# Sums of squares for the first norm: four tiles moved from ScalarE and VectorE to GpSimd

## The chip, the cores and the metric

One core of a Trainium2 chip runs the whole program in a single launch. The metric is the time on the device in microseconds (us). The kernel before takes 2427.35 us, the median of three runs.

## The reference

A two-layer encoder is applied to two groups of tokens with shared weights. With 16 meta tokens put ahead of each, the groups have 528 and 272 tokens, 800 in all; the model width is 1024 and the hidden width of each feed-forward network 2816. Each layer does:

```
h = h + 0.5 * swiglu(rms_norm(h, g1))     # first network of the layer
h = h + mixer(rms_norm(h, gm))            # windowed attention and pooling, or a 2-D DFT
h = h + 0.5 * swiglu(rms_norm(h, g2))     # second network
rms_norm(x, g) = x * rsqrt(mean(x*x) + eps) * g
swiglu(x) = (silu(x @ w_gate) * (x @ w_up)) @ w_down
```

The change touches only `mean(x*x)` of the very first norm, for which `h` is the input itself.

## The kernel before, in words

`h` lies in SBUF with the 1024 channels on partitions, as eight tiles of 128 channels by 800 tokens (fp32). Every fp32 product is made as three products of halves: an operand is split into a high part (ScalarE rounds it) and a low part (VectorE subtracts the high part from the original), and TensorE adds hi\*hi, hi\*lo and lo\*hi. Weights come in quarters of 128 x 512 from HBM into a ring of six places (`raw`), issued by SyncE in one fixed order; ScalarE makes `w_hi` (L871) and either VectorE makes `w_lo` (L1279), or ScalarE writes minus the weight (L870) and GpSimd issues a DMA that adds the weight to it (L759).

The order of each engine's work is written out by hand, and semaphores tie the engines together. The start of the first network goes like this:

- SyncE loads the tiles of `h` in the order 0, 2, 4, 6, 1, 3, 5, 7 (L641), with the first weights between them.
- ScalarE makes `xf_hi`, the high part of each tile times its gain, as three instructions of 392, 136 and 256 columns (L914). VectorE makes `xf_lo` from `h` and `xf_hi`, again three instructions for a tile (L1324). After its second and its sixth tile VectorE makes one `w_lo` (L1279).
- TensorE runs 40 instructions to warm up (L2203), then waits for the first `w_lo` and does the four weight units of the first hidden tile (`plain_unit(0)`, L2069), 24 matmuls each.
- In the meantime ScalarE squares the eight tiles (L897, then L902) and VectorE adds them up in `sum_sq_x` (L1310), seven adds. In VectorE's order the difference of the token halves (`t1_sum`, L1334) stands behind the second of them; in ScalarE's order the weights of the next units stand between squares four and five.
- After the four units TensorE waits for the last add and makes the sum over partitions (`statistics`, L2000). VectorE takes the variance (L1403), GpSimd the power -1/2 (L741), VectorE spreads it on a diagonal (L1411), and TensorE broadcasts it (L2010) after the first unit of the second hidden tile. Then follow the three other units of that tile and the Strassen products of the third (L2050 to L2052).

The fourth network (`ffn(3)`) has the same order of work at its start, with 384 in place of 392 columns. GpSimd has nothing to do between two small fills near the start and its first DMA (L759). The squares go to three buffers in turn and the semaphores count squares (`sq_done`) and adds (`sum_done`) whichever engine makes them.

Of the kernel before, what the change touches and what calls it, by code (L numbers as in the profile page):

```python
# [292 lines left out]
TILES = ((0, 2, 4, 6, 1, 3, 5, 7),) + (tuple(range(KD)),) * (N_FFN - 1)  # L293
EARLY = (1, 2)

WARM_UP = 20

SUMS = ("T1", "T2", "T3", "N4")
N_FORM = KD + len(SUMS)
# [70 lines left out]
def build(nc, x, gains, sinks, ident_in, alibi_in, alibi_end_in, sink_end_in, edges_in, pool_w_in,  # L370
# [6 lines left out]
    def sb(name, shape, dt=f32):  # L377
        return ctx.enter_context(nc.sbuf_tensor(name, shape, dt))
# [8 lines left out]
    def sem(name):  # L387
        return ctx.enter_context(nc.semaphore(name))
# [5 lines left out]
    h = sb("h", [P, KD, T])  # L394
# [110 lines left out]
    h_in = [sem(f"h_in{k}") for k in range(KD)]  # L505
# [35 lines left out]
    sq_done = sem("sq_done")  # L541
    sum_done = sem("sum_done")
# [18 lines left out]
    def norm_of(stage):  # L561
        return NORMS.index(stage)

    def sums_of(i, n):

        return (squares_x[n % 3], sum_sq_x) if NORMS[i] in NORM_FFN else (square_g, sum_sq_g)

    def norm_of_ffn(f):
        return NORMS.index(("ffn1_0", "ffn2_0", "ffn1_1", "ffn2_1")[f])
# [158 lines left out]
    def _(pool):  # L728
# [3 lines left out]
        def power(i):  # L732

            pool.wait_ge(var_done, i + 1)
            if i == norm_of("mix_1"):
                for s, (rows, at) in enumerate(FT):
                    c = slice(0, 5) if s == 0 else slice(5, 8)
                    last = nc.gpsimd.tensor_tensor(rstd_tok[0:rows, c], var[0:rows, c],
                                                   minus_half[0:rows, c], ALU.pow)
            else:  # L740
                last = nc.gpsimd.tensor_tensor(rstd_tok[0:100, :], var[0:100, :],  # L741
                                               minus_half[0:100, :], ALU.pow)
            last.then_inc(rstd_tok_done, 1)
# [9 lines left out]
        def low_parts(a, b):  # L753

            for n in range(a, b):
                if n in LOW_AT:
                    u = W_UNITS[n]
                    pool.wait_ge(negative_done, NEGATIVE_AT[n])
                    pool.dma_start(w_lo[:, n % NS, 0:u.cols], source(LOADS[u.of[u.kind]].what),  # L759
                                   accum_op=ALU.add).then_inc(low_made[n % NS], 16)  # L760

        def network(f, name):
            first = GU[f][0] + (6 if f in EARLY else 8)
            low_parts(GU[f][0], first)
            power(norm_of(name))
            low_parts(first, DN[f][0])

        network(0, "ffn1_0")

        pool.wait_ge(unit_done, WIN[0])  # L770
# [80 lines left out]
    def _(act):  # L851
# [21 lines left out]
        def weights_to(k, limit=N_UNITS):  # L873

            while made[0] < N_UNITS and HI_ORDER[made[0]] < limit and due(HI_ORDER[made[0]]) <= k + HI_AHEAD:
                weight_hi(HI_ORDER[made[0]])
                made[0] += 1
# [13 lines left out]
        def squares(i, n, m):  # L891

            square, sum_sq = sums_of(i, n)
            if n == 0:
                if i:
                    act.wait_ge(stat_done, i)
                A.activation(sum_sq[:, :], h[:, m, :], ACT.Square).then_inc(sq_done, 1)  # L897
            else:
                ahead = 3 if NORMS[i] in NORM_FFN else 1
                if n > ahead:  # L900
                    act.wait_ge(sum_done, 7 * i + n - ahead)
                A.activation(square[:, :], h[:, m, :], ACT.Square).then_inc(sq_done, 1)  # L902
# [15 lines left out]
        def t1_gain(f):  # L918

            i, C, at = norm_of_ffn(f), FFN_COLS[f], FORM_AT["T1"]  # L920
            act.wait_ge(form_added, added_at(f, "T1"))
            for k in range(KP):
                last = A.activation(xf32[:, at, k, 0:C], xf32[:, at, k, 0:C], ACT.Copy,
                                    scale=gain[:, i * KD + 2 * k:i * KD + 2 * k + 1])
            last.then_inc(t1_gained, 1)
# [26 lines left out]
        def late_squares(f, n0, n1):  # L952

            if f not in EARLY:
                for n in range(n0, n1):
                    squares(norm_of_ffn(f), n, TILES[f][n])

        def silu(J):
            W, g = 2 * FFN_COLS[J // FF_TILES], gate[J % FF_TILES % 2]
            act.wait_ge(scaled, SCALED_AT[J])  # L960
            A.activation(g[:, 0:W], g[:, 0:W], ACT.Silu).then_inc(silu_done, 1)
# [21 lines left out]
        def lead(f):  # L983

            n0, n1, J = GU[f][0], GU[f][1], f * FF_TILES
            early = f in EARLY
            weights_to(n0)
            if early:
                t1_gain(f)
                weights_to(n0 + 1)  # L990
                form_high(f, "T1")
                weights_to(n0 + 2)
                form_high(f, "T2")
                weights_to(n0 + 3)
                form_high(f, "T3")
            else:
                late_squares(f, 0, 4)
                weights_to(n0 + 1)
                late_squares(f, 4, KD)
                t1_gain(f)  # L1000
                weights_to(n0 + 2)
                form_high(f, "T1")
                weights_to(n0 + 3)
                form_high(f, "T2")

            weights_to(n1)
            if early:
                silu(J)
            weights_to(n1 + 1)
            if early:  # L1010
                act_form_high(J, "B11")
            else:
                silu(J)
            weights_to(n1 + 2)
            if early:
                act_form_high(J, "T1")
            else:
                form_high(f, "T3")
                act_form_high(J, "B11")
            weights_to(n1 + 3)  # L1020
            form_high(f, "N4")
            if not early:
                act_form_high(J, "T1")
# [227 lines left out]
    def _(dve):  # L1251
# [137 lines left out]
        def late_squares(f, n0, n1):  # L1389
            if f not in EARLY:  # L1390
                for n in range(n0, n1):
                    add_square(norm_of_ffn(f), n)
# [47 lines left out]
        def ffn(f, norm_before, norm_after):  # L1440
# [103 lines left out]
            def lead():  # L1544

                n0, n1, J = GU[f][0], GU[f][1], f * FF_TILES
                early = f in EARLY
                weights_to(n0)
                if early:
                    t1_sum(f)  # L1550
                    weights_to(n0 + 1)
                    t2_sum(f)
                    variance(norm_before)
                    weights_to(n0 + 2)
                    diagonal(norm_before)
                    form_low(f, "T1")
                    weights_to(n0 + 3)
                    less_t2(f, "T3")
                    spread(norm_before)
                else:  # L1560
                    late_squares(f, 0, 3)
                    t1_sum(f)
                    late_squares(f, 3, 6)
                    weights_to(n0 + 1)
                    late_squares(f, 6, KD)
                    weights_to(n0 + 2)
                    variance(norm_before)
                    t2_sum(f)
                    weights_to(n0 + 3)
                    diagonal(norm_before)  # L1570
                    form_low(f, "T1")

                weights_to(n1)
                if early:
                    plain_gate(0, J)
                else:
                    less_t2(f, "N4")
                weights_to(n1 + 1)
                if early:
                    less_t2(f, "N4")  # L1580
                    product(0, J)
                else:
                    spread(norm_before)
                    plain_gate(0, J)
                weights_to(n1 + 2)
                if early:
                    act_sum(0, J, "T1")
                    form_low(f, "T2")
                    act_form_low(0, "B11")
                else:  # L1590
                    less_t2(f, "T3")
                    product(0, J)
                    act_sum(0, J, "T1")
                weights_to(n1 + 3)
                if early:
                    form_low(f, "T3")
                else:
                    form_low(f, "T2")
                    act_form_low(0, "B11")
# [153 lines left out]
            for m in range(KD):  # L1753
                n = DN[f][m]
# [6 lines left out]
            n = DN[f][KD - 1] + 2  # L1761
# [188 lines left out]
    def _(pe):  # L1950
# [250 lines left out]
        pe.wait_ge(setup_done, 2)  # L2201
        for n in range(WARM_UP):
            M.matmul(banks[:, 7, 0:P], ones[:, :], ones[:, :], start=True, stop=True)  # L2203
# [335 lines left out]
```

## Time and profile before

| what | before |
|---|---|
| median of 3 runs (lowest, highest) | 2427.35 us (2427.19, 2429.03) |
| the profiled execution's own time | 2430.05 us |
| its span, first to last instruction | 2428.2 us |
| mean granted clock of TensorE | 0.992 |
| TensorE busy | 98% of the span |
| VectorE, ScalarE, GpSimd busy | 73%, 52%, 16% |

Times in rows are counted in us from the start of the span. A row of a timeline gives start, duration, engine, line, operation, tiles and, in brackets, the idle time before it and what ended it; instructions of one line that follow each other are merged, with their count. PE is TensorE, DVE VectorE, ACT ScalarE, POOL GpSimd, SP SyncE. A duration holds any time in which the instruction stood issued and could not go on.

### The profile page before, as it was taken

The numbers are of one execution on the slowest core, as the hardware profiler recorded it, in microseconds if no ns is written. First come the engines' busy times: TensorE is split into PE (matmuls) and PEld (weight loads), VectorE is DVE, ScalarE is ACT, GpSimd is POOL, SyncE is SP. The second block draws the span as 40 slices with busy tenths as digits, with TensorE's granted clock in tenths as the row PEclk, the third lists the DMA queues.
The fourth block names the chain that finished last, engine by engine and source line by source line (L and its number), as shares of the span: only waits on it lengthen the run. The fifth ranks groups of instructions, "written<-read, shape, count | busy, mean of one in ns | idle before, by whom it ended". The sixth has DMA issues, their size and how long they took to land.

```text
span 2428.2 us, 37340 instructions
## 1 busy us (share of the span) xinstructions
PE 2384.9 (98%) x13356; PEld 2331.9 (96%) x13356; DVE 1765.5 (73%) x3268; ACT 1264.3 (52%) x2384; POOL 394.4 (16%) x450
## 2 busy tenths in 40 slices
PE   8999999999899999999999999999999999999998
PEld 8999999999579999999999999999999899999997
DVE  7878877653745778778666877877655888887864
ACT  7555555531645555655545555555543565555552
POOL 1111111106001111111101111111102311111110
PEclk9999999999999999999999999999999999999999
DMA  5555555422004455555534555555421555555552
GB/s 153 120 123 123 125 123 122 113 91 74 18 25 98 92 122 122 122 122 122 120 87 98 122 122 122 122 120 120 105 71 42 127 120 124 123 122 125 128 115 72
DMA packets 142455, 261.88 MB, mean 108 GB/s; under 512 B 16193, under 2 KB 25793, under 8 KB 142145
## 3 DMA queue, kind: packets, MB, share of 16 engines
q1 hardware_dynamic: 89856, 164.06, 23.9%
q0 software_dynamic: 52416, 95.44, 23.5%
q8 instruction: 108, 1.77, 0.3%
q14 instruction: 75, 0.61, 0.1%
HBM read 256.30 MB, written 3.15 MB: 107 GB/s over the span
## 4 chain that ended last, share of the span: by engine, by line
PE 92%; DVE 3%; issue 2%; ACT 2%; DMA 1%; POOL 0%; SPq 0%; DVEq 0%; POOLq 0%; ACTq 0%
PE banks L2051 16%; PE banks L2052 16%; PE banks L2050 16%; PE banks L1964 13%; PE banks L2123 7%; PE banks L2124 7%; PE banks L2125 7%; PE banks L2069 5%; PE banks L1957 3%; PE banks L2258 1%; ACT xf_hi L914 0%; PE banks L2236 0%; PE banks L2000 0%; PE banks L2224 0%; DVE xf_lo L1324 0%
## 5 line engine op out<-in xcount | busy, mean ns | idle before, releaser
L2051 PE MATMUL banks<-xf_lo,w_hi 128*128 128x400 f32 (+2 forms) x2240 | 766.9, 342 | 0.0
L2050 PE MATMUL banks<-xf_hi,w_hi 128*128 128x400 f32 (+2 forms) x2240 | 764.6, 341 | 2.0 <-ACT p L1072 1.7
L2052 PE MATMUL banks<-xf_hi,w_lo 128*128 128x400 f32 (+2 forms) x2240 | 765.0, 342 | 0.0
L759 POOL DMA_DIRECT2D w_lo<-gate_up_dram x268 | 232.1, 869 | 1350.2 <-ACT w_lo L870 1343.9
L871 ACT ACTIVATE w_hi<-w_sum 128x512 fp32r<-128x512 f32 x464 | 286.0, 626 | 273.2 <-DVE w_sum L1263 130.9
L2050 PEld LDWEIGHTS banks<-xf_hi,w_hi 128*128 128x128 f32 x2240 | 420.1, 188 | 3.4 <-issue 3.4
L2052 PEld LDWEIGHTS banks<-xf_hi,w_lo 128*128 128x128 f32 x2240 | 422.4, 189 | 0.0
L2051 PEld LDWEIGHTS banks<-xf_lo,w_hi 128*128 128x128 f32 x2240 | 420.4, 188 | 0.0
L870 ACT ACTIVATE w_lo<-raw 128x512 fp32r<-128x512 f32 x364 | 228.3, 627 | 233.5 <-PE banks L2052 113.1
L1279 DVE TENSOR_TENSOR w_lo<-w_sum,w_hi 128x512 fp32r<-128x512 f32 x464 | 319.3, 688 | 9.5 <-ACT w_hi L871 9.5
L871 ACT ACTIVATE w_hi<-raw 128x512 fp32r<-128x512 f32 (+2 forms) x460 | 275.3, 603 | 72.4 <-PE banks L1964 72.4
L2123 PE MATMUL banks<-act_hi,w_hi 128*128 128x400 f32 (+2 forms) x896 | 306.5, 342 | 1.6 <-issue 1.6
L2124 PE MATMUL banks<-act_lo,w_hi 128*128 128x400 f32 (+2 forms) x896 | 305.1, 340 | 0.0
L2125 PE MATMUL banks<-act_hi,w_lo 128*128 128x400 f32 (+2 forms) x896 | 305.0, 340 | 0.0
L1529 DVE SCALAR_TENSOR_TENSOR h<-banks,h 128x400 f32<-128x400 f32 (+4 forms) x624 | 249.7, 447 | 21.2 <-PE banks L2125 20.2
L2123 PEld LDWEIGHTS banks<-act_hi,w_hi 128*128 128x128 f32 x896 | 168.2, 188 | 6.3 <-issue 4.4
L2124 PEld LDWEIGHTS banks<-act_lo,w_hi 128*128 128x128 f32 x896 | 168.2, 188 | 0.0
L2125 PEld LDWEIGHTS banks<-act_hi,w_lo 128*128 128x128 f32 x896 | 168.2, 188 | 0.0
L1504 DVE TENSOR_TENSOR act_lo<-act,act_hi 128x400 fp32r<-128x400 f32 (+2 forms) x192 | 119.7, 631 | 40.4 <-ACT act_hi L980 40.4
L759 POOL DMA_DIRECT2D w_lo<-down_dram x96 | 83.3, 867 | 384.8 <-ACT w_lo L870 384.8
L1263 DVE TENSOR_TENSOR w_sum<-raw 128x512 f32<-128x512 f32 x112 | 77.0, 687 | 84.4 <-PE banks L2052 84.3
L1086 ACT ACTIVATE up<-banks 128x400 f32<-128x400 f32 (+2 forms) x80 | 40.0, 500 | 168.3 <-PE banks L2052 168.3
(223 smaller groups left out, 3543.8 us busy)
## 6 DMA issues: line engine op xcount, KB each, us to landing
raw<-gate_up_dram SPq DMA_DIRECT2D x352, 256.0 KB, 5.1
w_lo<-gate_up_dram POOLq DMA_DIRECT2D x268, 256.0 KB, 5.9
raw<-down_dram SPq DMA_DIRECT2D x128, 256.0 KB, 4.7
w_lo<-down_dram POOLq DMA_DIRECT2D x96, 256.0 KB, 6.4
raw<-down_rest_dram SPq DMA_DIRECT2D x64, 192.0 KB, 2.4
raw<-w_in_dram SPq DMA_DIRECT2D x20, 256.0 KB, 3.2
raw<-w_fourier_dram SPq DMA_DIRECT2D x8, 576.0 KB, 3.8
raw<-w_out_dram SPq DMA_DIRECT2D x16, 256.0 KB, 3.3
```

Source lines behind the costliest of these rows:

```text
L759: pool.dma_start(w_lo[:, n % NS, 0:u.cols], source(LOADS[u.of[u.kind]].what), accum_op=ALU.add).then_inc(low_made[n % NS], 16)
L870: A.activation(w_lo[:, n % NS, 0:u.cols], source, ACT.Copy, scale=-1.0).then_inc(negative_done, 1)
L871: A.activation(w_hi_of(n), source, ACT.Copy).then_inc(w_hi_done, 1)
L1279: V.tensor_tensor(w_lo_of(n), source, as32(w_hi_of(n)), ALU.subtract).then_inc(w_ready, 1)
L1529: last = V.scalar_tensor_tensor(h[:, m, t:t + n], banks[:, bank, c0:c0 + n], 0.5, h[:, m, t:t + n], ALU.mult, ALU.add)
L1964: ins = M.matmul(banks[:, bank + half, 0:cols], a, b[:, half * cols:(half + 1) * cols], start=first and j == 0, stop=last and j == 2)
L2050: M.matmul(out, a_hi, b_hi, start=fresh and k == 0, stop=False, skip_group_check=True)
L2051: M.matmul(out, a_hi, b_lo, start=False, stop=False, skip_group_check=True)
L2052: ins = M.matmul(out, a_lo, b_hi, start=False, stop=k == KP - 1, skip_group_check=True)
L2123: M.matmul(out, a_hi, b_hi, start=fresh and k == 0, stop=False, skip_group_check=True)
L2124: M.matmul(out, a_hi, b_lo, start=False, stop=False, skip_group_check=True)
L2125: ins = M.matmul(out, a_lo, b_hi, start=False, stop=k == 1, skip_group_check=True)
```

## The change

In the first network the squares of the first four tiles of `h` (tiles 0, 2, 4, 6) and the three adds that join them are made by GpSimd, ahead of everything else that it does for that network, each as soon as the tile has landed. ScalarE squares only the other four; before the first of these it waits for GpSimd's three adds. VectorE makes four adds in place of seven, and two of them now stand ahead of `t1_sum` and two behind it.

```diff
+POOL_SQUARES = 4
@@ GpSimd, ahead of network(0, "ffn1_0")
+        for n in range(POOL_SQUARES):
+            m = TILES[0][n]
+            square, sum_sq = sums_of(0, n)
+            pool.wait_ge(h_in[m], 16)
+            nc.gpsimd.tensor_tensor(square[:, :] if n else sum_sq[:, :], h[:, m, :], h[:, m, :], ALU.mult)\
+                .then_inc(sq_done, 1)
+            if n:
+                pool.wait_ge(sq_done, n + 1)
+                if n > 1:
+                    pool.wait_ge(sum_done, n - 1)
+                nc.gpsimd.tensor_tensor(sum_sq[:, :], sum_sq[:, :], square[:, :], ALU.add).then_inc(sum_done, 1)
@@ ScalarE, squares(i, n, m)
+                if i == norm_of("ffn1_0") and n == POOL_SQUARES:
+                    act.wait_ge(sum_done, POOL_SQUARES - 1)
@@ ScalarE, lead(f)
-                late_squares(f, 0, 4)
+                late_squares(f, POOL_SQUARES if f == 0 else 0, 4)
@@ VectorE, lead()
-                    late_squares(f, 0, 3)
+                    late_squares(f, POOL_SQUARES if f == 0 else 0, 6 if f == 0 else 3)
                     t1_sum(f)
-                    late_squares(f, 3, 6)
+                    if f:
+                        late_squares(f, 3, 6)
```

## Rows read from the trace of the kernel before

**Rows 1.** TensorE's timeline in the first network.
```profile
10.94 0.62 PE L2069 MATMUL banks<-xf_hi,w_hi 128*128 128x392 f32 x2 [3.26 <-DVE w_lo L1279]
...
16.87 0.52 PE L2069 MATMUL banks<-xf_hi,w_hi 128*128 128x392 f32 x2
...
31.61 2.18 PE L2000 MATMUL banks<-ones,sum_sq_x 128*100 128x1 f32 x16 [1.80 <-DVE sum_sq_x L1310]
...
54.65 0.34 PE L2050 MATMUL banks<-xf_hi,w_hi 128*128 128x392 f32 x1
```
**Rows 2.** Stretches: from:to, length, busy us (instructions) of each engine, granted clock, DMA.
```profile
11.90:15.40 3.50, 3.50 (x13) 3.49 (x12) 3.50 (x10) 3.50 (x10) 0.00 (x0) 0.51 1.05 398
...
32.40:39.20 6.80, 6.80 (x26) 6.80 (x26) 5.38 (x12) 3.81 (x4) 3.10 (x3) 0.50 0.63 115
...
692.90:697.60 4.70, 4.70 (x14) 4.66 (x15) 3.70 (x4) 3.17 (x5) 0.00 (x0) 0.50 0.00 0
...
1926.60:1928.80 2.20, 2.20 (x22) 2.19 (x22) 0.00 (x0) 2.20 (x4) 0.64 (x1) 1.00 0.41 72
```
**Rows 3.** VectorE's timeline from its first instruction to the last add.
```profile
7.78 2.50 DVE L1324 SCALAR_TENSOR_TENSOR xf_lo<-h,gain,xf_hi 128x392 fp32r<-128x392 f32 x6 [7.78 <-ACT xf_hi L914]
10.19 0.69 DVE L1279 TENSOR_TENSOR w_lo<-raw,w_hi 128x512 fp32r<-128x512 f32 x1
11.18 4.93 DVE L1324 SCALAR_TENSOR_TENSOR xf_lo<-h,gain,xf_hi 128x392 fp32r<-128x392 f32 x12 [0.29 <-ACT xf_hi L914]
...
24.41 1.86 DVE L1334 TENSOR_TENSOR xf<-h 128x544 f32<-128x544 f32 x2
26.18 5.37 DVE L1310 TENSOR_TENSOR sum_sq_x<-sum_sq_x,square_x 128x800 f32<-128x800 f32 x5
```
**Rows 4.** ScalarE's timeline: the first square.
```profile
20.76 0.86 ACT L897 ACTIVATE sum_sq_x<-h 128x800 f32<-128x800 f32 x1
```
**Rows 5.** GpSimd's and its queue's timeline: first DMA, and the first power.
```profile
19.41 1.05 POOL L759 DMA_DIRECT2D w_lo<-gate_up_dram  x1 [18.43 <-ACT w_lo L870]
...
34.07 1.71 POOL L741 TENSOR_TENSOR rstd_tok<-var,minus_half 100x8 f32<-100x8 f32 x1 [1.17 <-DVE var L1403]
...
L741 POOLq MODIFY_POOL_CONFIG  x2: 359/359/359, 32.6 to 32.6; - x2
```
**Rows 6.** GpSimd's timeline in the pooling mixer, VectorE idle or on other operands.
```profile
573.64 1.57 POOL L781 TENSOR_TENSOR pool_a<-u_pad 128x831 f32<-128x831 f32 x1
...
560.78 1.95 POOL L801 TENSOR_TENSOR u_pad<-pool_a,u_pad 128x816 f32<-128x816 f32 x1
...
582.11 2.25 POOL L800 TENSOR_SCALAR pool_a<-pool_b 128x816 f32<-128x816 f32 x1
```
**Rows 7.** GpSimd and VectorE side by side in the pooling mixer.
```profile
575.16 0.68 DVE L1279 TENSOR_TENSOR w_lo<-raw,w_hi 128x512 fp32r<-128x512 f32 x1
575.30 1.98 POOL L785 TENSOR_TENSOR pool_b<-pool_a 128x829 f32<-128x829 f32 x1
575.16 2.66 DVE L1279 TENSOR_TENSOR w_lo<-raw,w_hi 128x512 fp32r<-128x512 f32 x2
577.35 1.89 POOL L785 TENSOR_TENSOR pool_a<-pool_b 128x825 f32<-128x825 f32 x1
```
**Rows 8.** GpSimd and VectorE side by side ahead of the fourth network.
```profile
1885.48 1.75 POOL L824 TENSOR_TENSOR w_sum<-raw 128x512 f32<-128x512 f32 x1
1886.74 0.90 DVE L1324 SCALAR_TENSOR_TENSOR xf_lo<-h,gain,xf_hi 128x384 fp32r<-128x384 f32 x1 [0.68 <-ACT xf_hi L914]
```
**Rows 9.** ScalarE's timeline: its first instructions, on the first two tiles.
```profile
5.05 1.28 ACT L914 ACT_TABLE_LOAD   x1 [5.05 <-DMA h<-x_dram]
6.35 2.53 ACT L914 ACTIVATE xf_hi<-h,gain 128x392 fp32r<-128x392 f32 x6
```
**Rows 10.** TensorE's timeline at the start of the fourth network.
```profile
1927.29 1.49 PE L2000 MATMUL banks<-ones,sum_sq_x 128*100 128x1 f32 x16
...
1946.90 0.34 PE L2050 MATMUL banks<-xf_hi,w_hi 128*128 128x384 f32 x1
```

## Prediction

> **What bounds the kernel now.** I read the page first: TensorE is busy for 98% of the span and the chain that ended last runs through it, so a saving counts only if TensorE stands still or runs slowly for it. Next I read TensorE's timeline in the first network. Before its first weight unit it idles 3.26 us until VectorE has the first `w_lo`, and before `statistics` it idles 1.80 us, from 29.81 to 31.61, until VectorE has the last add of the squares [rows 1]. The second wait is what the change can take away. Then I read the granted clock by stretches. It is 0.51 of 2.4 GHz, which is the lower level of 1.2, from 11.9 to 15.4, a microsecond after the first idle time, and again 0.50 from 32.4 to 39.2, after the 1.80 us of idling and the first thin matmuls of `statistics` [rows 2]. So the second wait costs twice: itself, and slow matmuls behind it. The fourth network shows its price: there `statistics` comes with no wait and at full clock [rows 2], and from its first matmul to the first Strassen product 1946.90 - 1927.29 = 19.61 us pass [rows 10]. With 392 columns for 384, 2% on some 17 us of matmuls, that is 19.95. The first network takes 54.65 - 31.61 = 23.04 [rows 1]. The difference, 3.1 us, is the slow clock.
>
> Last I read what VectorE does meanwhile, since TensorE's first `w_lo` hangs on it. From 7.78 it makes the six `xf_lo` parts of two tiles in 2.50 us, then the `w_lo` that ends at 10.88; TensorE starts at 10.94 [rows 1, 3]. This stretch, 5 to 18 us, is where the change puts GpSimd's work.
>
> **What is removed.** ScalarE loses four squares of 0.86 us, the first at 20.76 [rows 4]. VectorE loses three adds at 5.37 / 5 = 1.07 us [rows 3]. With nothing else changed, the first square left would start behind two weight instructions, near 21.9, the adds behind it would end near 29, and TensorE would not wait: -1.8 - 3.1 = -4.9 us. That is all there is to win.
>
> **What GpSimd's work costs.** Seven instructions on 128 x 800. No row shows a multiply of a tile by itself there. The nearest is the add of a tensor to itself one column further, 1.57 us for 831 columns, which gives 1.52 for 800; the add in place of two different tensors took 1.95 for 816, which gives 1.91 [rows 6]. I take 1.52 for the four multiplies and 1.91 for the three adds; the bounds are all seven at 1.52 and all seven at the scalar form's 2.25 [rows 6], which is 2.2 for 800.
>
> Their cover is gone, though. The pooling mixer shows GpSimd and VectorE taking turns when each reads two tensors of SBUF. GpSimd's add, issued at 575.30, behind a `w_lo` that VectorE ends at 575.84, lasts 1.98 to 577.28; VectorE's second `w_lo`, 0.60 behind the first, does not end until 577.82; GpSimd's next add waits for that in turn and lasts 1.89 [rows 7]. The fourth network's start shows the same for the very instruction of L1324: issued at 1886.74, it lasted 0.90 and ended 0.41 after GpSimd's had, at 1887.23 [rows 8]. So one of VectorE's instructions passes between two of GpSimd's, not more. Behind GpSimd it needs 0.54 for 512 columns and 0.41 for 384, so 0.42, 0.16 and 0.28 for 392, 136 and 256. Behind VectorE GpSimd needs 577.28 - 575.84 = 1.44, and 1.42 the next time, in place of 1.57: 0.14 less, so 1.38 a multiply and 1.77 an add.
>
> The Trainium skill states this as a rule that speaks against the change: a VectorE instruction with two SBUF inputs and a GpSimd instruction that reads SBUF shut each other out, whole instructions long ("SBUF — State Buffer", Who interferes with whom). By it, without the 0.14 that the rows show as overlap, the first `w_lo` below would come about 1.1 us later and the sum be +4.6 instead of +3.5. The rows' figure is used.
>
> **The sum.** The first tile is there at 5.05 [rows 9], so multiply 1 ends at 6.57 and multiply 2, with 0.08 between, at 8.17. (ScalarE's six parts of the first two tiles follow each other without a wait from 6.35 on [rows 9], so the second tile is there near 7.6 at the latest, which would make all that follows 0.9 later.) VectorE's first `xf_lo`, due at 7.78, waits for that. Then they alternate: VectorE to 8.59, add 1 to 10.36, 10.52, multiply 3 to 11.90, 12.18, add 2 to 13.95, 14.37, multiply 4 to 15.75, 15.91, add 3 to 17.68, VectorE's sixth part to 17.96. Only now comes the first `w_lo`: 18.6 in place of 10.88. TensorE starts 7.7 us later.
>
> From there to the end of the first hidden tile's units took 29.81 - 10.94 = 18.87 us, of it 3.5 at half clock. After a gap of 11 us I expect the low level from the start, for as long as it lasted after the thin work before the output projection, 4.7 to 4.9 us [rows 2]: 0.7 us more. The bounds are no slow stretch, -1.2 (VectorE's second `w_lo` then holds TensorE), and +1. So `statistics` can start at 18.6 + 18.87 + 0.7 = 38.2.
>
> The squares are in time for that. ScalarE's weights for the seventh unit wait for TensorE's first unit, which took 5.93 [rows 1], so until 25.3; four squares then end by 29.6. VectorE, 7.7 behind its old order at first, gets through twelve parts (4.93), a `w_lo`, six parts and two more `w_lo` by 27.8; two adds, 1.86 of `t1_sum` and two adds [rows 3] end at 33.9. TensorE does not wait: `statistics` at 38.2, not 31.61, is +6.6, and the clock kept behind it gives back 3.1. **Sum: +3.5 us**, from 2430.05 of the profiled execution to 2433.6, and from the median, 2.7 below that execution, to 2430.9.
>
> GpSimd's other work costs nothing: its first DMA was issued at 19.41 [rows 5], behind add 3, and the next ones wait for ScalarE. SyncE's reload of the first ring place waits for the first `w_lo` and so comes 7.7 later, but is read only after 25.3. ScalarE's new wait holds four squares and all weights behind it, but GpSimd's third add is 8 us ahead of it.
>
> **The rivals.**
>
> - **A, the forecast (0.6).** By the bounds: multiplies and adds all at the fast price -1.2, all seven at 1.91 +1.6, the slow stretch -1.2 to +0.3 around what I took. Its own range is +1 to +6, 2428.4 to 2433.4.
> - **B, no turns (0.1).** A square reads one tensor twice, and the rows show turns only for two different addresses. If GpSimd's work passes beside VectorE's, only the gain is left: -4.9, 2422.5, half of it past the bound of 0.2%.
> - **C, GpSimd dearer or later (0.18).** All seven at 2.2 add 4 x 0.7 + 3 x 0.3 = 3.7: +7.2. A late first multiply pushes the whole alternation. The rows speak against lateness: GpSimd's configuration for the power was issued at 32.6, took 0.36, and the power ran at 34.07 with no excess [rows 5]; 1.1 us after the fills is before the first tile lands. The Trainium skill has about 6 us for the first call of freshly loaded GpSimd code ("GPSIMD Engine Reference", Instruction dispatch); with that from 1.3 us on, multiply 1 would begin at 7.3, an estimate, and the sum would be +5.7. No run here shows it.
> - **D, more than one of VectorE's instructions between two of GpSimd's (0.12).** With two, the six parts are done before add 2, the first `w_lo` ends near 15.7, and the sum is +0.6: 2428.0. Rows 7 speak against it.
>
> **How the numbers follow.** Two runs without a change differ by up to 0.1%; I call 0.2%, 4.85 us, the bound. Slower than that are most of C and a sixth of A: 0.28. Faster is half of B: 0.06. The rest, 0.66, is within. The range 2426.5 to 2434.5 holds A, D and C to +7, and leaves out B and C's end.
>
> **What will show it.** If right: GpSimd's seven instructions last to about 18 with VectorE's `xf_lo` parts stretched to 1.5 to 2 us between them; TensorE's first unit waits for `w_lo` until about 18.6; `statistics` follows with no wait near 38; the clock is 1.00 from there to 42. It is wrong if the first unit still starts near 11 (B) or near 16 (D), if `statistics` still waits for an add, or if the clock falls behind it even so.

## The result, and the profile after

The changed kernel takes 2432.34 us (median of 13 runs, 2431.24 to 2434.61) beside 2427.94 for the kernel before (13 runs on the same chip, 2424.59 to 2430.62). The ratio is 1.002 with a 95% interval from 1.0012 to 1.0027, which is 2.9 to 6.6 us more; the medians differ by 4.4. So it is slower, by an amount at the edge of what I called measurable. The forecast was +3.5 us.

The chain of the changed kernel that ended last, its first compute steps (start, duration, what):

```profile
7.35 8.39 DVE xf_lo L1339 x6
15.74 2.29 DVE w_lo L1294
18.08 19.71 PE banks L2085 x96
```

The end of the program hangs on VectorE's first six parts and then on the first `w_lo`. The same six parts took 2.50 us before, the `w_lo` 0.69 [rows 3]. What stretches them stands beside them on GpSimd, here its timeline in the changed kernel (L774 multiplies, L780 adds):

```profile
4.69 1.52 POOL L774 TENSOR_TENSOR sum_sq_x<-h 128x800 f32<-128x800 f32 x1 [3.70 <-DMA h<-x_dram]
6.17 1.51 POOL L774 TENSOR_TENSOR square_x<-h 128x800 f32<-128x800 f32 x1
7.76 2.07 POOL L780 TENSOR_TENSOR sum_sq_x<-sum_sq_x,square_x 128x800 f32<-128x800 f32 x1
10.16 1.61 POOL L774 TENSOR_TENSOR square_x<-h 128x800 f32<-128x800 f32 x1 [0.32 <-DMA h<-x_dram]
11.85 2.07 POOL L780 TENSOR_TENSOR sum_sq_x<-sum_sq_x,square_x 128x800 f32<-128x800 f32 x1
13.89 1.57 POOL L774 TENSOR_TENSOR square_x<-h 128x800 f32<-128x800 f32 x1
15.54 1.93 POOL L780 TENSOR_TENSOR sum_sq_x<-sum_sq_x,square_x 128x800 f32<-128x800 f32 x1
```

And VectorE's timeline of the same kernel, three of the six parts one by one, the first `w_lo`, and the last adds:

```profile
8.03 1.97 DVE L1339 SCALAR_TENSOR_TENSOR xf_lo<-h,gain,xf_hi 128x136 fp32r<-128x136 f32 x1
...
10.31 1.88 DVE L1339 SCALAR_TENSOR_TENSOR xf_lo<-h,gain,xf_hi 128x392 fp32r<-128x392 f32 x1
...
14.01 1.73 DVE L1339 SCALAR_TENSOR_TENSOR xf_lo<-h,gain,xf_hi 128x256 fp32r<-128x256 f32 x1
15.66 2.36 DVE L1294 TENSOR_TENSOR w_lo<-raw,w_hi 128x512 fp32r<-128x512 f32 x1
...
30.82 2.08 DVE L1325 TENSOR_TENSOR sum_sq_x<-sum_sq_x,square_x 128x800 f32<-128x800 f32 x2
```

Read the two side by side by their ends. The part of 8.03 ends at 10.00, 0.17 behind add 1 (9.83). The one of 10.31 ends at 12.19, 0.42 behind multiply 3 (11.77). The one of 14.01 ends at 15.74, 0.28 behind multiply 4 (15.46), and the `w_lo` at 18.02, 0.55 behind add 3 (17.47). The row of 136 columns lasts longer than that of 392: most of what is recorded as its duration is the wait for GpSimd's turn. Only the ends behind GpSimd (0.17, 0.28, 0.42 and 0.55) follow the columns (136, 256, 392 and 512). A column of busy times hides this: in the window from 7 to 18 us VectorE counts as busy for 10.65 of 11 us.

ScalarE's timeline has the four squares that are left:

```profile
26.16 3.14 ACT L917 ACTIVATE square_x<-h 128x800 f32<-128x800 f32 x4
```

TensorE's timeline, the rows that answer to [rows 1]:

```profile
18.08 1.02 PE L2085 MATMUL banks<-xf_hi,w_hi 128*128 128x392 f32 x2 [9.84 <-DVE w_lo L1294]
...
37.63 1.49 PE L2016 MATMUL banks<-ones,sum_sq_x 128*100 128x1 f32 x16
...
57.51 0.34 PE L2066 MATMUL banks<-xf_hi,w_hi 128*128 128x392 f32 x1
```

TensorE starts at 18.08 instead of 10.94, `statistics` has no wait in its row any more, and the first Strassen product comes at 57.51 instead of 54.65. Windows of the changed kernel (busy time of TensorE, its weight loads, VectorE, ScalarE, GpSimd; then the granted clock), which answer to [rows 2]:

```profile
18.08:23.00 4.92, 4.92 (x15) 4.92 (x16) 4.92 (x13) 3.04 (x6) 1.93 (x2) 0.50 0.54 110
...
37.60:44.40 6.80, 6.80 (x47) 6.50 (x46) 5.24 (x11) 1.51 (x1) 2.58 (x2) 1.00 0.31 50
```

The clock is at its lower level, 1.2 GHz, for 4.92 us from the late start on, and stays at 2.4 through `statistics` and the 6.8 us behind it, where before it was 0.50.

One thing is needed to read the totals below. From the first Strassen product to the end of the span, nothing differs between these kernels, yet the profiles (span less that place) give 2372.2 to 2377.5 us there (before 2373.55, after 2374.29). So the place of the first Strassen product tells what an edit did in the first network more finely than the median of a whole run does, and both are given. It is the place in one execution, though, and moves by some tenths of a us with the landing of the first tiles (the first landed between 4.62 and 5.13). An early experiment that moves this place by 3 us can stay inside the interval of the total.

### The profile page after: what moved, and what is told of

Read it like the earlier page. It is cut to its first block, busy times and chain, and to the rows that moved or that the text cites. A ratio compares the mean times of both kernels' runs of the same rounds, so it can differ in the third digit from the quotient of the medians.

```text
span 2431.8 us, 37341 instructions
## 1 busy us (share of the span) xinstructions
PE 2384.8 (98%) x13356; PEld 2331.2 (96%) x13356; DVE 1771.3 (73%) x3265; ACT 1261.4 (52%) x2380; POOL 407.1 (17%) x457
## 3 DMA queue, kind: packets, MB, share of 16 engines
q8 instruction: 108, 1.77, 0.3%
## 4 chain that ended last, share of the span: by engine, by line
PE 93%; DVE 3%; issue 2%; ACT 1%; DMA 1%; POOL 0%; DVEq 0%; POOLq 0%; SPq 0%; ACTq 0%
PE banks L2067 16%; PE banks L2068 16%; PE banks L2066 16%; PE banks L1980 13%; PE banks L2139 7%; PE banks L2140 7%; PE banks L2141 7%; PE banks L2085 6%; PE banks L1973 3%; PE banks L2274 1%; DVE xf_lo L1339 1%; DVE w_lo L1294 1%; PE banks L2252 0%; PE banks L2240 0%; PE banks L2016 0%
```

## The experiments

**The theory:** GpSimd's and VectorE's instructions with two operands in SBUF take turns, so GpSimd's seven push TensorE's start back by some 7 us; against that stands a saving of 4.9 us, the wait before `statistics` and the slow clock behind it. Rivals: the lateness comes from something else in the change (the squares' new order, ScalarE's new wait), or from GpSimd being busy at all. In the code below, lines that are left out are marked by `...`, and the semaphore counts at the ends of lines are left out.

### The extra work alone

Nothing is removed; GpSimd only does the seven instructions on buffers that nobody reads, ahead of its first network.

```
+            nc.gpsimd.tensor_tensor(square_g[:, :] if n else sum_sq_g[:, :], h[:, m, :], h[:, m, :], ALU.mult)
...
+            if n:
+                nc.gpsimd.tensor_tensor(sum_sq_g[:, :], sum_sq_g[:, :], square_g[:, :], ALU.add)
```

> The kernel before, with GpSimd's four multiplies and three adds added at the same place but on buffers of their own that nobody reads; ScalarE and VectorE keep all eight squares and seven adds. Theory (GpSimd and VectorE take turns, and that alone delays the start): TensorE's first weight unit starts near 18.1 us as with the change. VectorE's last early w_lo then ends near 27, its seven adds and t1_sum (9.4 us) near 36.4, still ahead of 37.6, so statistics does not wait either and the clock holds: the same time as the change, +3 to +5 us against before. What the change takes off ScalarE and VectorE would then be worth nothing in it. Rival 1 (the change does save 4.9 us at statistics, and GpSimd's work costs 8 to 9): +8 to +9 us. Rival 2 (the late start has another cause than GpSimd's work, such as the tiles' loads): start near 11 us, 0 us.

Measured: 2433.26 against 2429.82 us, ratio 1.0017 (1.0008 to 1.0026). TensorE's timeline of it:

```profile
18.30 1.02 PE L2079 MATMUL banks<-xf_hi,w_hi 128*128 128x392 f32 x2 [10.11 <-DVE w_lo L1289]
...
37.68 1.49 PE L2010 MATMUL banks<-ones,sum_sq_x 128*100 128x1 f32 x16
...
57.57 0.34 PE L2060 MATMUL banks<-xf_hi,w_hi 128*128 128x392 f32 x1
```

and VectorE's last adds:

```profile
30.97 5.37 DVE L1320 TENSOR_TENSOR sum_sq_x<-sum_sq_x,square_x 128x800 f32<-128x800 f32 x5
```

The same start and the same end of the stretch as the change (57.57 and 57.51), with ScalarE and VectorE still doing all squares and adds. What the change takes off those two engines is therefore worth nothing in it. Once TensorE starts 7 us late, ScalarE and VectorE have the time for all eight squares and seven adds (until 36.34) before `statistics` (37.68), so the wait and the slow clock go away without any removal.

### The changed order, with fills in place of reads

From the changed kernel: each of GpSimd's seven becomes two fills of the same output.

```
-            nc.gpsimd.tensor_tensor(square[:, :] if n else sum_sq[:, :], h[:, m, :], h[:, m, :], ALU.mult)
+            nc.gpsimd.memset(square[:, :] if n else sum_sq[:, :], 1.0)
+            nc.gpsimd.memset(square[:, :] if n else sum_sq[:, :], 1.0)
...
-                nc.gpsimd.tensor_tensor(sum_sq[:, :], sum_sq[:, :], square[:, :], ALU.add)
+                nc.gpsimd.memset(sum_sq[:, :], 4.0)
+                nc.gpsimd.memset(sum_sq[:, :], 4.0)
```

> The change with each of GpSimd's seven instructions replaced by two fills with a constant, which read nothing from SBUF; so the squares of four tiles are left out of the sum. Waits, order and engines are those of the change; GpSimd is busy about 0.8 us for a fill, 11 us in all. Theory (VectorE's second operand and GpSimd's reads shut each other out): VectorE's xf_lo parts run at their old pace, TensorE starts at 10.5 to 11.3 us, statistics follows the fourth unit without a wait near 29.8, the clock holds behind it: -4 to -5.5 us against before. Rival (any GpSimd instruction in that stretch holds VectorE up, or the waits of GpSimd's chain do): start at 15 to 18 us, 0 to +4 us.

Measured: 2424.60 against 2429.82 us, ratio 0.9983 (0.9974 to 0.9992). VectorE's timeline, and one of GpSimd's fills:

```profile
7.80 2.50 DVE L1345 SCALAR_TENSOR_TENSOR xf_lo<-h,gain,xf_hi 128x392 fp32r<-128x392 f32 x6 [7.80 <-ACT xf_hi L935]
...
11.23 4.93 DVE L1345 SCALAR_TENSOR_TENSOR xf_lo<-h,gain,xf_hi 128x392 fp32r<-128x392 f32 x12 [0.33 <-ACT xf_hi L935]
```

```profile
8.28 0.77 POOL L784 MEMSET sum_sq_x<- 128x800 f32 x1
```

and TensorE's:

```profile
29.70 1.49 PE L2022 MATMUL banks<-ones,sum_sq_x 128*100 128x1 f32 x16
...
49.59 0.34 PE L2072 MATMUL banks<-xf_hi,w_hi 128*128 128x392 f32 x1
```

This kernel leaves the squares of four tiles out of the sum. The parts run at the old pace (2.50 and 4.93, as in [rows 3]) beside fourteen fills, and the first Strassen product comes 5.06 us before that of the kernel before. It is GpSimd's reading that costs, not its being busy, and the saving of 4.9 us is there to be had. GpSimd's new waits and ScalarE's cost nothing.

### Two squares only

From the kernel before: GpSimd makes the first two squares, ScalarE the other six, VectorE keeps all seven adds. GpSimd is then nearly done when VectorE's first part is due.

```
+        for n in range(2):
...
+            nc.gpsimd.tensor_tensor(square[:, :] if n else sum_sq[:, :], h[:, m, :], h[:, m, :], ALU.mult)
...
+                if i == 0 and n == 2:
+                    act.wait_ge(sq_done, 2)
...
-                late_squares(f, 0, 4)
+                late_squares(f, 0 if f else 2, 4)
```

> The kernel before with only two multiplies on GpSimd, the squares of the first two tiles to land; ScalarE makes six squares, VectorE all seven adds in the old order. Theory (GpSimd costs only where its reads stand beside VectorE's; in the profile of the change these two multiplies ran from 4.7 to 7.7 us, before VectorE had begun): TensorE starts at 10.9 to 11.3 us; VectorE's adds begin right behind its last early w_lo, near 20.5, in place of 22.4, and end near 29.9; statistics waits 0 to 0.3 us and the clock holds: first Strassen product near 50, -4 to -5 us against before. Rival (any early work on GpSimd costs the first w_lo more than it gives): start later than 13 us, -2 to +2 us.

Measured: 2425.25 against 2428.36 us, ratio 0.999 (0.9982 to 0.9999). As one interval that nearly touches 1 settles little, the same kernel was run again:

> The kernel with two multiplies on GpSimd once more, for a second interval beside the first, whose upper end was 0.9999. Theory: first Strassen product near 50 again, 4.7 us ahead of before, ratio 0.9975 to 0.999. Rival (the gain in the first network is lost later in the program): ratio 1.000, with the time from the first Strassen product to the end 3 us or more above the 2373.6 us of before in this profile too.

Measured: 2424.49 against 2427.65 us, ratio 0.9988 (0.9979 to 0.9997). The first run's timelines of GpSimd and of TensorE:

```profile
6.23 1.52 POOL L772 TENSOR_TENSOR square_x<-h 128x800 f32<-128x800 f32 x1
```

```profile
30.02 1.57 PE L2008 MATMUL banks<-ones,sum_sq_x 128*100 128x1 f32 x16
...
49.99 0.34 PE L2058 MATMUL banks<-xf_hi,w_hi 128*128 128x392 f32 x1
```

The second multiply ends at 7.75, 0.34 after VectorE's first part was issued at 7.41, and nothing follows it; the six parts take 2.63 instead of 2.50. `statistics` has no wait, and the first Strassen product is at 49.99 (50.08 in the second run): 4.66 and 4.57 us earlier than before. From there to the end the second profile takes 2373.0 us, no more than before (2373.55), so the gain is not lost later in the program. Two squares off ScalarE bring nearly all that four squares and three adds were to bring. The medians gain less, 3.1 and 3.2 us. Both intervals lie below 1, so this version is faster than the kernel before, and the changed kernel is slower than that.

### Four squares, the adds left on VectorE

The same with four multiplies (and ScalarE's wait before its fifth square); the other two of GpSimd's multiplies fall among the second group of VectorE's parts.

```
+        for n in range(4):
...
+            nc.gpsimd.tensor_tensor(square[:, :] if n else sum_sq[:, :], h[:, m, :], h[:, m, :], ALU.mult)
...
+                if i == 0 and n == 4:
+                    act.wait_ge(sq_done, 4)
...
-                late_squares(f, 0, 4)
+                late_squares(f, 0 if f else 4, 4)
```

> The kernel before with the four multiplies of the change on GpSimd, but all seven adds on VectorE in the old order. Theory (each two-operand instruction of GpSimd that stands beside VectorE's parts costs its own 1.4 to 1.6 us, the first two cost nothing): only the third and fourth multiply cost, and both fall behind the first w_lo, near 10.2 and 12. TensorE starts at 10.5 to 11.3, the second unit starts 2 to 3 us late, near 19, the adds end well before the fourth unit does, near 32, statistics does not wait and the clock holds: first Strassen product near 52, -2 to -3 us against before. Rival (GpSimd's adds, which are in place, are what holds VectorE, not its multiplies): no turn lost, first Strassen product near 49.7, -4.5 to -5 us.

Measured: 2427.99 against 2427.65 us, ratio 0.9998 (0.9988 to 1.0008). VectorE's and TensorE's timelines:

```profile
11.61 6.33 DVE L1332 SCALAR_TENSOR_TENSOR xf_lo<-h,gain,xf_hi 128x392 fp32r<-128x392 f32 x12 [1.02 <-ACT xf_hi L922]
```

```profile
18.59 0.63 PE L2077 MATMUL banks<-xf_hi,w_hi 128*128 128x392 f32 x2 [1.44 <-DVE w_lo L1287]
...
51.37 0.34 PE L2058 MATMUL banks<-xf_hi,w_hi 128*128 128x392 f32 x1
```

The twelve parts take 6.33 instead of 4.93: one turn behind GpSimd, 1.4 us, about what a multiply takes (1.52 alone), though the multiply reads one tensor twice. Two turns were expected; the third multiply ran mostly in the 1.02 us in which VectorE waited for ScalarE, and only the fourth cost a whole turn. TensorE then waits 1.44 for the second `w_lo`. In the first network the version gains 3.3 us, 1.4 less than with two squares. The interval of the total does not show that gain; the reading rests on the one profile.

### The work held back until the first `w_lo`

From the changed kernel: all that GpSimd does after its first two multiplies waits for VectorE's first `w_lo`. If lateness of the start alone were the trouble, this would cure it.

```
+                if n == 1:
+                    pool.wait_ge(w_ready, LO_AT[0])
```

> The change with GpSimd's work behind the first two multiplies held back until VectorE has made the first w_lo. Theory (whatever VectorE has to do with two tensors of SBUF loses the turns): TensorE starts near 11 us as in the kernel before, but the twelve parts up to VectorE's second w_lo lose about 8 us, the second unit starts near 24 and statistics at 37 to 39: no better than the change, +3 to +5.5 us against before. Rival (only the way to the first w_lo is short of time, and TensorE has slack behind it): -3 to -5 us.

Measured: 2432.29 against 2428.36 us, ratio 1.002 (1.0011 to 1.003). VectorE's and TensorE's timelines:

```profile
11.71 11.97 DVE L1341 SCALAR_TENSOR_TENSOR xf_lo<-h,gain,xf_hi 128x392 fp32r<-128x392 f32 x12 [0.64 <-ACT xf_hi L931]
```

```profile
11.13 0.62 PE L2087 MATMUL banks<-xf_hi,w_hi 128*128 128x392 f32 x2 [2.49 <-DVE w_lo L1296]
...
17.23 0.96 PE L2087 MATMUL banks<-xf_hi,w_hi 128*128 128x392 f32 x2 [3.71 <-DVE xf_lo L1341]
...
58.58 0.34 PE L2068 MATMUL banks<-xf_hi,w_hi 128*128 128x392 f32 x1
```

GpSimd's first add, with no VectorE instruction ahead of it in that turn:

```profile
11.22 1.92 POOL L782 TENSOR_TENSOR sum_sq_x<-sum_sq_x,square_x 128x800 f32<-128x800 f32 x1 [3.04 <-DVE w_lo L1296]
```

TensorE starts on time and then stands for the next parts, which take 11.97 instead of 4.93: five of the twelve are held, one by each of GpSimd's five instructions, and the seven behind them run at the old pace. The loss only moved, and the first Strassen product is at 58.58, no better than with the change. It is the turns, wherever TensorE is waiting for VectorE.

### GpSimd reading one operand

From the kernel before, like the first experiment, but with a form that has one tensor for input, on buffers that nobody reads.

```
+            nc.gpsimd.tensor_scalar(square_g[:, :] if n else sum_sq_g[:, :], h[:, m, :], 0.5, None, ALU.mult)
...
+                nc.gpsimd.tensor_scalar(sum_sq_g[:, :], square_g[:, :], 0.5, None, ALU.mult)
```

> The kernel before with seven instructions on GpSimd that scale one tensor by a constant (2.2 us each alone) at the place of the change's seven, on buffers of their own; ScalarE and VectorE keep all their work. Theory (one read of GpSimd is enough to shut VectorE's second operand out for the whole instruction): VectorE's parts wait 2 us each, TensorE starts near 20 to 23 us, +5 to +9 us. Rival (only two reads of GpSimd's take VectorE's turn, or one read shares): start at 11 to 16 us, -1 to +2 us.

Measured: 2426.74 against 2428.36 us, ratio 0.9993 (0.9983 to 1.0003). The theory in its wider form, that any reading by GpSimd takes whole turns, falls. GpSimd's and VectorE's timelines, two of GpSimd's seven, then the twelve parts together and three of them one by one:

```profile
12.05 2.32 POOL L772 TENSOR_SCALAR square_g<-h 128x800 f32<-128x800 f32 x1
14.46 2.38 POOL L776 TENSOR_SCALAR sum_sq_g<-square_g 128x800 f32<-128x800 f32 x1
```

```profile
11.69 6.68 DVE L1334 SCALAR_TENSOR_TENSOR xf_lo<-h,gain,xf_hi 128x392 fp32r<-128x392 f32 x12
...
12.23 0.94 DVE L1334 SCALAR_TENSOR_TENSOR xf_lo<-h,gain,xf_hi 128x136 fp32r<-128x136 f32 x1
...
14.03 0.35 DVE L1334 SCALAR_TENSOR_TENSOR xf_lo<-h,gain,xf_hi 128x136 fp32r<-128x136 f32 x1
...
14.69 1.21 DVE L1334 SCALAR_TENSOR_TENSOR xf_lo<-h,gain,xf_hi 128x392 fp32r<-128x392 f32 x1
```

Beside instructions of 2.2 to 2.4 us with hardly a pause between them, twelve parts take 6.68. With whole turns they would have needed a GpSimd instruction each. But GpSimd still takes something. The part of 12.23, issued just behind GpSimd's instruction of 12.05, lasts 0.94; the next of 136 columns, at 14.03, lasts 0.35. The part of 14.69, just behind GpSimd's of 14.46, lasts 1.21, where 392 columns take 0.62 in the kernel before. So each of GpSimd's instructions holds one VectorE instruction for 0.6 us (0.3 the first time), the one issued next after it, and the others run at their old pace: three such waits are the 1.75 us by which the twelve parts are longer. The held part ends at 13.17 and 15.90, long before GpSimd does (14.37 and 16.84). GpSimd itself goes from 2.21 to at most 2.38. The run tells one form from another; whether the number of operands makes the difference is not shown.

TensorE's timeline has the rest:

```profile
19.02 0.62 PE L2079 MATMUL banks<-xf_hi,w_hi 128*128 128x392 f32 x2 [2.68 <-DVE w_lo L1289]
...
53.36 0.34 PE L2060 MATMUL banks<-xf_hi,w_hi 128*128 128x392 f32 x1
```

TensorE started 0.9 us later than before (11.82) and stood 2.68 for the second `w_lo`; so its fourth unit ended at 33.48, behind the last add (32.24), `statistics` came without a wait and the clock held. In this profile the first Strassen product was 1.3 us earlier than before, although this kernel does more work than that one and none of it faster.

### The wait removed by order alone

Without GpSimd: `t1_sum`, VectorE's 1.86 us between its adds, moved behind them.

```
                     late_squares(f, 0, 3)
-                    t1_sum(f)
+                    if f:
+                        t1_sum(f)
                     late_squares(f, 3, 6)
...
                     late_squares(f, 6, KD)
+                    if not f:
+                        t1_sum(f)
```

> The kernel before with nothing on GpSimd; VectorE makes t1_sum of the first network (1.86 us) behind the seven adds instead of between the second and the third. Theory (the 1.8 us wait for the last add is paid twice, once as a wait and once as slow clock): the adds end near 29.9, statistics waits 0.1 to 0.3 us, the clock stays at 1.00 behind it: -4 to -5 us. Rival (the slow clock comes from the thin matmuls of statistics, whatever stands ahead): statistics 1.6 us earlier and the clock at 0.50 behind it all the same: -1.5 to -2 us.

Measured: 2431.56 against 2429.82 us, ratio 1.0007 (0.9998 to 1.0016). A miss. The steps that explain it, from the timelines of ScalarE, GpSimd, VectorE and TensorE:

```profile
32.26 2.16 ACT L923 ACTIVATE xf<-xf,gain 128x392 f32<-128x392 f32 x4 [3.83 <-DVE xf L1334]
```

```profile
35.24 0.88 POOL L759 DMA_DIRECT2D w_lo<-gate_up_dram  x1 [9.21 <-ACT w_lo L870]
35.91 2.15 POOL L741 TENSOR_TENSOR rstd_tok<-var,minus_half 100x8 f32<-100x8 f32 x1
```

```profile
38.09 0.99 DVE L1411 TENSOR_TENSOR plain_act_h<-ident,rstd_tok 100x800 f32<-100x800 f32 x1 [0.88 <-POOL rstd_tok L741]
```

```profile
30.51 1.57 PE L2003 MATMUL banks<-ones,sum_sq_x 128*100 128x1 f32 x16 [0.26 <-DVE sum_sq_x L1310]
...
39.14 1.59 PE L2013 MATMUL banks<-plain_act_h,ones 100*128 100x392 f32 x6 [2.69 <-DVE plain_act_h L1411]
...
54.90 0.34 PE L2053 MATMUL banks<-xf_hi,w_hi 128*128 128x392 f32 x1
```

The wait for the adds shrinks to 0.26, as meant. But ScalarE's gains now wait 3.83 for `t1_sum`, the weights queued behind them come late, and with them the DMA issue that stands ahead of the power in GpSimd's queue; so the power starts 1.84 later than before ([rows 5]: 34.07), and TensorE waits 2.69 for the broadcast of its result instead. The clock dips there: 0.72 from 40 to 46. From `statistics` to the first Strassen product it is 54.90 - 30.51 = 24.39 us, 4.4 more than the 19.95 without a wait and a dip: nearly the whole saving is paid again, 8 us further on.

### TensorE kept busy ahead of `statistics`

From the kernel before: five matmuls of ones by ones, 1.27 us, ahead of `statistics` in TensorE's queue, to part the two halves of the saving.

```
+                    if f == 0:
+                        for n in range(5):
+                            M.matmul(banks[:, 7, 0:P], ones[:, :], ones[:, :], start=True, stop=True)
                     statistics(i)
```

> The kernel before with five matmuls of 128 x 128 by 128 fp32 ones put into TensorE's queue ahead of statistics of the first network, about 1.65 us, so that most of the wait for the last add is filled with work of no use. statistics comes no earlier, near 31.6 us. Theory (the standing still ahead of statistics is what lowers the clock): clock 1.00 behind it, first Strassen product 3.1 us earlier: -2.5 to -3.2 us. Rival (the clock falls because of the thin matmuls of statistics): clock 0.50 from 32.4 to 39.2 as before: 0 to +0.3 us.

Measured: 2428.38 against 2429.82 us, ratio 0.9995 (0.9986 to 1.0004). The window behind `statistics`, columns as above, and TensorE's timeline:

```profile
32.40:39.20 6.80, 6.72 (x45) 6.44 (x46) 5.14 (x12) 4.70 (x6) 3.47 (x3) 1.00 0.61 109
```

```profile
32.48 1.57 PE L2000 MATMUL banks<-ones,sum_sq_x 128*100 128x1 f32 x16 [0.67 <-DVE sum_sq_x L1310]
...
52.45 0.34 PE L2050 MATMUL banks<-xf_hi,w_hi 128*128 128x392 f32 x1
```

`statistics` still comes late (0.87 later than before here, since a tile of the input landed later in this execution), but with 0.67 us of idling ahead of it instead of 1.80 the clock stays at 1.00. From there to the first Strassen product it is 52.45 - 32.48 = 19.97 us, 3.07 less than before. That is the size of the second term of the saving, in one profile of each kernel. The total's interval holds no change as well as 3 us. The cause is shown less firmly than the size: between these two profiles the clock also differs from 10 to 18 us (0.79 before, 1.00 here), where the edit changes nothing. In other profiles neither idling of about that length nor the thin matmuls lowered it by themselves: 1.69 us of idling ahead of matmuls of full width were followed by 1.00 from 18 to 28 us in this run, with the order changed and with two squares, and `statistics` without a wait was followed by 1.00 in the changed kernel.

## Why the prediction was right

**The start.** Predicted from the landing of the first tile to TensorE's first unit: 18.6 - 5.05 = 13.55 us. Measured: the tile landed 0.43 earlier in this execution (4.62), and 18.08 - 4.62 = 13.46. The prices held: multiplies alone 1.52 and 1.51 (taken: 1.52), the second and third add 1.73 behind VectorE's end (taken: 1.77), and add 3 ended at 17.47 (forecast: 17.68). (The row of 1.95 from which I took the price of an add, L801, is a subtraction; the adds cost the same, 1.92 on 128 x 800 in the held-back run.) The overlap of the turns is thus there, and whole instructions one behind the other would have come out too late. The 1.1 us that I gave for that case do not follow from 0.14 alone: five of GpSimd's instructions go behind one of VectorE's in the sum, which is 0.7.

**The order of turns** was off in two places that cancel, by luck. Between add 1 and multiply 3 two of VectorE's parts passed, because GpSimd waited 0.32 for the third tile. So the sixth part came before add 3, and the first `w_lo` itself lost the turn to it. I had the sixth part behind add 3 and the `w_lo` free.

**The slow stretch.** From the start to `statistics` I gave 18.87 + 0.7 = 19.57 us. It took 37.63 - 18.08 = 19.55, with the lower clock for 4.92 us (forecast: 4.7 to 4.9).

**The squares in time.** Four squares by 29.6, adds by 33.9, no wait. They ended at 29.30 and 32.90, and `statistics` came 4.7 us later without one.

**The clock behind it.** 57.51 - 37.63 = 19.88 us to the first Strassen product; 19.95 was forecast. The fourth network's row was the right measure for a stretch without the dip.

**The sum.** At the first Strassen product the change is 57.51 - 54.65 = 2.86 us late, 3.3 with the earlier landing put back; +3.5 was forecast. The rest of the program differs by 0.74 between the two profiles, for no reason that the change gives; together that is the 3.54 by which the two profiled executions differ. The medians' +4.4 has an interval of 2.9 to 6.6.

**The rivals.** B (no turns for a multiply that reads one tensor twice) is out: the part of 10.31 ends 0.42 behind multiply 3. C's late first call did not come: the first multiply began at 4.69, 0.07 behind the tile's landing, and took 1.52, the second 1.51. D's two instructions in one gap happened once, from GpSimd's wait for a tile, and not as a rule; the held-back run shows the alternation again, in the five parts that are held there.

**What I had not seen** is how the sum is made. I had a loss of 7.7 + 0.7 and a gain of 4.9 from the removed squares and adds. The loss is right, the gain is right in size, but the removal is not its cause in this kernel: with the squares and adds all left in place the time is the same (57.57). Lateness at the start is made good by 4.9 us because VectorE and ScalarE, which had been late, are no longer so. Only where TensorE starts on time and is not held behind it, as with two squares, does taking work off ScalarE earn anything.

## What to carry to other kernels

Before work goes to GpSimd, look at what VectorE does at that time: beside VectorE's two-operand instructions a GpSimd `tensor_tensor` costs VectorE nearly its own whole duration, once for each instruction, so it belongs in a stretch where VectorE is idle or is not waited for, here the first 2.7 us after the first tile has landed. Move the least that removes the wait (two squares did nearly what four squares and three adds were to do). And when a step is moved behind another to remove a wait, follow the queues of all engines that its reader feeds up to the next place where TensorE waits, since the new order only carried the wait there.

## What the runs showed of the hardware

- **A GpSimd instruction that reads SBUF holds one VectorE instruction, and its form sets for how long.** Twelve VectorE parts take 4.93 us alone and beside fills, 11.97 with five of GpSimd's `tensor_tensor` beside them, 6.68 with its `tensor_scalar`. A `tensor_tensor` holds the part until its own end; a `tensor_scalar` of 2.2 to 2.4 us holds it for 0.3 to 0.6 us, and the VectorE instructions behind that one run on at their own pace. The Trainium skill says that a VectorE instruction with two SBUF inputs contends with a GpSimd instruction that reads SBUF and not with one that only writes it ("SBUF — State Buffer", Who interferes with whom), and that the second to issue fully blocks ("SBUF — State Buffer", Summary: rules for kernel authors). The fills agree and the two-operand form agrees, up to an overlap of 0.1 to 0.2 us a turn; the one-operand form differs (6.68, with no part held for a whole instruction), and there the measurement decides.
- **GpSimd's `tensor_tensor` has two prices.** A multiply of a tile by itself took 1.52 us, an add of two different tensors 1.92 (in the held-back run, issued at 11.22), both on 128 x 800. An add of a tensor to itself one column further had the lower price too, 1.57 for 831 columns [rows 6], so the operation is not the reason; whether the two inputs lie in one tensor may be.
- **The clock kept its level with less idle time ahead of thin work, in one execution of each kernel.** With 1.80 us of idling ahead of the thin matmuls of `statistics` it fell to 0.50, the lower level of 1.2 GHz, for 6.8 us [rows 2]; with 0.67 us of idling, behind five small matmuls that compute nothing, it stayed at 1.00.
